# A hybrid decoder trunk: three engines' head-group loops written out, and five tile loads moved ahead of copies

### Which function is being tuned?

```python
def dilated_attn_mixer(x, kv_bufs, p0, w_in, w_out):
    h = jnp.einsum('btd,de->bte', x, w_in)          # D -> (3*3+1)*D
    ...
    for g, (window, dil) in enumerate(GROUPS):
        q, k, v = qkv[:, :, g, 0], qkv[:, :, g, 1], qkv[:, :, g, 2]
        k_ctx = k if kv_bufs is None else jnp.concatenate([kv_bufs[g][:, :, 0], k], axis=1)
        v_ctx = v if kv_bufs is None else jnp.concatenate([kv_bufs[g][:, :, 1], v], axis=1)
        new_kv.append(jnp.stack([k_ctx[:, -keep:], v_ctx[:, -keep:]], axis=2))
        o, lse = dilated_group_attn(q, k_ctx, v_ctx, p0, window, dil, qb)
    ...
    wgt = jax.nn.softmax(jnp.stack(lses, axis=2), axis=2)
    o = jnp.einsum('btgh,btghe->bthe', wgt, o)
    return jnp.einsum('bte,ed->btd', o * jax.nn.silu(z), w_out), new_kv
```

### What was edited?

SyncE's program stays a loop; in each group the loads of the first five tiles of that group's sample attention are issued in the last unit of the group, ahead of that unit's copies, and no longer in the first units of the next. The programs of TensorE, ScalarE and VectorE run the same groups from a Python loop, so that the instructions of groups 1 to 3 are written out. GpSimd's program is unchanged.

```diff
@@ load_group (SyncE)
                     if not first:
-                        for t in range(STEP_AT[m], STEP_AT[m + 1]):
+                        for t in range(max(STEP_AT[m], RING), STEP_AT[m + 1]):
                             load_tile(hg - 1, t)
+                    if m == U_HG - 1:
+                        for t in range(RING):
+                            load_tile(hg, t)
 
                     if i == U_CH - 1:
                         copy_rows(0, hg * 2 + ch, 0)
@@ behind SyncE's loop
-            for t in range(TILES_HG + LAND):
+            for t in range(RING, TILES_HG + LAND):
                 load_tile(HG - 1, t)
@@ TensorE
-            with pe.Fori(1, HG) as hg:
+            for hg in range(1, HG):
                 group(hg, False)
@@ ScalarE
-            with act.Fori(1, HG) as hg:
+            for hg in range(1, HG):
                 group(hg, False)
@@ VectorE
-            with dve.Fori(1, HG) as hg:
+            for hg in range(1, HG):
                 group(hg, False)
```

### What does the profiler show before the change?

How to read it: one execution, slowest core, us unless ns; L and a number is a source line. 1 busy time by engine, 2 the same in 40 slices (tenths; PEclk the granted TensorE clock), 3 DMA queues, 4 the chain that set the end, 5 groups by cost and what they waited for, 6 DMA issues and landing times.

```text
span 1246.8 us, 28276 instructions
## 1 busy us (share of the span) xinstructions
PE 1129.0 (91%) x11628; PEld 1009.2 (81%) x11628; DVE 507.3 (41%) x1447; ACT 402.3 (32%) x689; POOL 419.4 (34%) x205
## 2 busy tenths in 40 slices
PE   7999984698799998999998799999799999968996
PEld 7999963597798997998887799798699888856656
DVE  5999996755404005034104131400503321172324
ACT  4444444422524233224224132322322322331122
POOL 3899980534532331231322132123023213322200
PEclk9999997699899999999999899999799999989998
DMA  9998789699999899789879678987967978998662
GB/s 326 379 339 293 282 276 308 225 339 360 329 361 353 297 357 351 255 292 322 310 244 371 214 262 330 323 291 273 337 215 274 327 287 285 327 341 317 245 249 94
DMA packets 68084, 372.71 MB, mean 299 GB/s; under 512 B 12528, under 2 KB 14960, under 8 KB 65264
## 3 DMA queue, kind: packets, MB, share of 16 engines
q1 hardware_dynamic: 67952, 370.87, 83.6%
HBM read 353.22 MB, written 192.21 MB: 437 GB/s over the span
## 4 chain that ended last, share of the span: by engine, by line
PE 59%; DVE 18%; issue 12%; DMA 4%; POOL 4%; ACT 2%; SPq 0%; DVEq 0%; POOLq 0%; ACTq 0%
PE pairA L463 10%; PE pairB L463 10%; PE pairA L464 9%; PE pairB L464 9%; DVE pairD L1215 4%; DMA ring<-k_tiles 4%; PE pairC L585 4%; POOL w_lo L1099 4%; DVE pairC L1215 3%; DVE res L1235 2%; PE pairD L538 2%; PE pairC L538 2%; PE pairA L780 2%; PE pairB L780 2%; DVE res L1247 1%
## 5 line engine op out<-in xcount | busy, mean ns | idle before, releaser
L1099 POOL TENSOR_TENSOR w_lo<-landing,w_hi 128x1024 fp32r<-128x1024 f32 x120 | 289.6, 2413 | 686.4 <-ACT w_hi L859 686.4
L859 ACT ACTIVATE w_hi<-landing 128x1024 fp32r<-128x1024 f32 x120 | 127.2, 1060 | 182.9 <-PE pairB L464 67.8
L463 PE MATMUL pairA<-act_hi,w_hi 128*128 128x288 f32 x416 | 129.3, 311 | 37.2 <-issue 14.4
L463 PE MATMUL pairB<-act_hi,w_hi 128*128 128x288 f32 x416 | 126.3, 304 | 2.8 <-DVE u_in L1195 1.3
L464 PE MATMUL pairA<-act_hi,w_hi 128*128 128x288 f32 x416 | 125.3, 301 | 0.0
L464 PE MATMUL pairA<-act_lo,w_hi 128*128 128x288 f32 x416 | 125.2, 301 | 0.0
L464 PE MATMUL pairA<-act_hi,w_lo 128*128 128x288 f32 x416 | 125.2, 301 | 0.0
L463 PE MATMUL pairA<-act_hi,w_lo 128*128 128x288 f32 x416 | 124.4, 299 | 0.0
L463 PE MATMUL pairA<-act_lo,w_hi 128*128 128x288 f32 x416 | 124.4, 299 | 0.0
L464 PE MATMUL pairB<-act_hi,w_lo 128*128 128x288 f32 x416 | 123.5, 297 | 0.0
L464 PE MATMUL pairB<-act_hi,w_hi 128*128 128x288 f32 x416 | 123.3, 296 | 0.0
(11 more groups left out here) (305 smaller groups left out, 2339.7 us busy)
## 6 DMA issues: line engine op xcount, KB each, us to landing
kept<-cache SPq DMA_DIRECT2D x64, 2040.0 KB, 16.0
landing<-w_units SPq DMA_DIRECT2D x120, 512.0 KB, 6.5
ring<-k_tiles SPq DMA_DIRECT2D x104, 512.0 KB, 5.8
ring<-v_tiles SPq DMA_DIRECT2D x104, 512.0 KB, 5.5
kept<-cache SPq DMA_DIRECT2D x16, 2016.0 KB, 20.4
kept<-cache SPq DMA_DIRECT2D x8, 960.0 KB, 14.2
kv_new<-kT SPq DMA_DIRECT2D x24, 288.0 KB, 2.2
kv_new<-vT SPq DMA_DIRECT2D x24, 288.0 KB, 8.8
```

The costliest lines, as they stand in the source:

```text
L463: pe.matmul(tok(at, 0, SPLIT), lhs, x[:, k, 0:SPLIT], start=first, stop=last)
L859: act.activation(w_hi[:, m % 2, :], landing[:, m % LAND, :], ACT.Copy).then_inc(hi_done, 1)
L1099: return pool.tensor_tensor(dst, src, hi.bitcast(F32), ALU.subtract)
```

### How long did it take before?

| what | value |
|---|---|
| time, median of 3 runs | 1246.91 us (1246.26 to 1254.79) |
| the profiled execution: its time, its span | 1248.59 us, 1246.8 us |
| TensorE busy (matmul) | 1129.0 us, 91% |
| VectorE, ScalarE, GpSimd busy | 507.3, 402.3, 419.4 us |
| DMA, mean over the span | 299 GB/s, 372.71 MB |
| a tile load (`ring<-k_tiles`), issue to landing, median | 5.8 us |
| a weight load (`landing<-w_units`), issue to landing, median | 6.5 us |

### What happened to the run time?

The kernel now needs 1.4% less time.

The kernel went from 1250.68 to 1232.19 us (medians of four runs each; 1246.26 to 1254.79 before, 1227.95 to 1236.86 after). The ratio is 0.9861, with a 95% interval of 0.9829 to 0.9894. A second comparison, on another occasion, gave 1247.05 to 1235.32 us, ratio 0.991 (0.9882 to 0.9939). Both intervals lie clear of 1; the gain is between 0.6% and 1.7%. The profiled execution took 1232.21 us, with a span of 1230.4 us, 16.4 us under the one before.

A forecast was written before the change was run, and what follows sets the result against it. TensorE was taken as the limit in the looped groups, so its idle places count: 1247 less 19 (jumps and slow matmuls), 7 (tail) and 2 (first start), plus 2 for late copies, gives 1221 us, between 1211 and 1234.

The forecast's parts named there:

- The stalls themselves: At TensorE's two jumps back between looped groups, the first projection matmul waits only for issue; all 14.4 us should go.
- The slower matmuls behind a stall: Behind each jump some 24 matmuls take 0.11 us extra; removing this gains about 5 us for two jumps.
- The loads at the looped groups' starts: At the two middle borders early loads matter only by stopping a tile wait from replacing the jump.
- the first looped group's start: Where the first looped group begins, up to 2 us should go through the early loads.
- The tail: Behind the last group, key tiles no longer wait for a first load: 7 us off, against perhaps 2 us given back.
- the ready tiles: Behind the last group, five tiles in the ring leave only tiles 5 and 6 to wait for: 7 us off.
- 2 us back for the copies: Some 7 MB of copies per group, issued later, run into the tail's loads: perhaps 2 us given back.
- the price of the next loads: In the tail, the loads of tiles 5 and 6 need 5.8 us from a free slot.
- The danger named: Fetching TensorE's long program behind busy DMA queues was the stall; it returns in straight-line code, late copies eat tail's gain: 1250 us.

### Why was the prediction right in its direction and too large in its size?

**The main cause of the measured outcome** is that TensorE no longer jumps back over the long body of its loop. Before, the first projection matmul of the second and third looped group stood for 8.5 and 5.9 us with nothing to wait for; after, it follows the work before it at once. From the last transpose ahead of such a border to the last of the 48 projection matmuls behind it TensorE took 17.7 and 15.3 us before, together 20.3 us more than the 6.4 us that each takes in the changed kernel. With the early loads alone both stalls stayed (7.8 and 9.2 us) and the stretches took 17.0 and 18.4 us; the kernel took 1248.05 us against 1252.2. With the loops written out and the loads left as they were the stretches took 6.4 us and the kernel 1241.25 us against 1252.2. With each of TensorE's groups in a loop of one turn, all branches there and only the long jump back gone, they took 6.4 us and the kernel 1239.5 us against 1252.2. With TensorE alone written out, ScalarE and VectorE still looping, they took 6.4 us as well and the kernel 1240.9 us against 1252.2.

The times alone would not have shown it: the last three ratios (0.9908, 0.9908, 0.9905) are no different from the second measurement of the whole change (0.991), and the first (0.986) is a little better. The same work in the traces separates them.

The Trainium skill, page "Runtime: NRT & Kernel Launch", section "Instruction fetch mechanics", says that prefetch is sequential and that a taken branch to a target outside the small window makes the engine wait for a DMA of the target. The traces agree: 5.9 to 9.2 us a jump here, none for branches without the jump. In each of the four stalls two packets of 16 KB of an instruction queue (q8) ran, and they ended 1.8 to 2.6 us ahead of the first matmul. That queue moved 92 packets in the two kernels where TensorE jumps back and 87 in the six traces where it does not.

**The stalls themselves: 14 us forecast, right.** All 14.4 us left the trace.

**The slower matmuls behind a stall: 5 us forecast, 5.9 us measured, right.** The granted clock at the two borders rose from 0.74 and 0.62 to 1.00, and the matmuls that had come every 0.24 us came every 0.13 us.

**The loads at the looped groups' starts: they keep a tile wait away, right, but not wholly.** Without the early loads tile waits of about 2 us stood at each border, with a clock of 0.91 and 0.92, and the looped groups ended 6.0 us later. With them waits of 1.5 and 1.3 us remained, for the first tile that did not fit in the five slots, and cost 3.2 us together with the slower matmuls behind them; the prediction had put them at nothing. They come from the copies that the change issues later: with each group's last copies left out they were gone. At the first looped group's start up to 2 us were forecast and 2.6 us measured. In the middle of the second looped group a stall of issue of 1.2 us, which the trace before does not have, cost 2.6 us with the matmuls behind it; no term stood for that. Jumps, clock and first start together were put at 21 us; up to the end of the looped groups 17.7 us were measured.

**The tail: 7 us off for the ready tiles and 2 us back for the copies, and here the prediction failed.** The tail begins with the first key tiles of the last group's sample attention, between the last prompt matmul and the output projection. That stretch took 15.6 us before and 14.6 us after, 1.0 us less. The step that failed is the price of the next loads, which were put at 5.8 us each from a free slot. The load of the sixth tile, the first that was not issued early, took over 11 us, as the copies, issued behind the early loads and not ahead of them, filled the DMA engines (busy share 1.02 from 1074 to 1084 us); the last of them landed at 1095.2 us and the sixth tile at 1097.9 us. Without those copies the same stretch took 7.6 us, the sixth tile was in within 4.3 us, and the kernel was 8.6 us faster. The 2 us for the copies should have been 7 in the tail, which is all that the ready tiles could bring, and 3 more at the two borders. The rest of the kernel was 2.3 us longer in the trace than before; that is not put down to the copies, as it was no shorter without them.

**The danger named, that the fetching of TensorE's program behind busy DMA queues makes a stall come back in the straight line,** was there in part. In the tail it was not new: 4.0 us before, 4.3 and 4.0 us after, amid dense small matmuls, and none with the late copies left out. The prediction had the 4.0 us in its trace and took it for part of the wait for the first tile. Before, that wait hid it; with the tiles ready, it came to the surface. The 1.2 us in the middle of the second looped group did come in: they were 1.1 to 2.6 us, at the same matmuls, in all six traces without the jump back. But with the early loads alone, where TensorE still loops, 1.4 us stood in that group too, so the written-out code is not shown to be their cause.

**The size.** Forecast was a gain of 26 us; the medians give 18.5 us and, the second time, 11.7 us, the two traces 16.4 us. The time of 1232.19 us lies in the stated range of 1211 to 1234 us, close to its upper end, and that is partly luck: the second comparison's 1235.32 us lies above it.

What stays open: why the early loads alone gained 4 us when its trace places only 2.6 us of them, and why the stretch behind the start of the output projection was 127.9 us in the trace before and 130.2 to 134.6 us in all others. The jumps of ScalarE and VectorE cost TensorE nothing at the borders (6.4 us with and without them); whether they cost anything elsewhere, the times do not say.

### What carries over to other kernels?

When an engine on the critical path waits for nothing at the first instruction of a loop's turn, count the jump back as the suspect, price it with the slow matmuls behind it, and write the loop out on that engine first. Where the effect is near the noise of the times, measure the same stretch of work in every trace, from one named instruction to another. Loads moved ahead of copies help only if the loads that follow do not then queue behind those copies: ask for each load of the next batch, too, what lies in front of it. A stall that sits beneath a longer wait is not removed with the wait; it has to be in the sum.

### What did the runs show of the hardware?

- TensorE can stand with nothing to wait for in straight-line code while bulk copies fill the DMA engines: 2.6 to 5.4 us in six traces, 4.3 us in the changed kernel's, in the first small matmuls of the tail (32 weight columns each, 16 of them started within some 0.25 us), and no such stall once the copies in flight were left out. That it waits for instructions is inferred: in each of the six traces a packet of 16 KB of the instruction queue q8 ended 1.0 to 1.5 us ahead of the first matmul behind it. With the copies in flight but TensorE held for 6.6 us by its first tile anyway, in the kernel with the loops written out and the loads as before, no such stall stood. DMA share in the 10 us ahead was 1.02 with the copies and 0.01 without. These are the windows of the changed kernel and of the one without late copies:

```profile
1074.00:1084.00 10.00, 7.72 (x139) 5.94 (x136) 8.51 (x31) 5.83 (x16) 0.00 (x0) 1.00 1.02 365
```

```profile
1074.00:1084.00 10.00, 7.80 (x142) 6.02 (x138) 8.49 (x31) 5.83 (x15) 0.00 (x0) 1.00 0.01 2
```

- The same 512 KB load took under 4.3 us on DMA engines that had been idle until shortly before (share 0.01 from 1074 to 1084 us) and over 11 us behind 7 MB of copies; its median over the kernel is 5.9 us.
- A loop of one turn, with its compare, its branches and its register addresses, cost nothing at the borders that the trace shows on TensorE (6.4 us for the stretch, with it and without); a jump back over the long body cost a stall of 5.9 to 9.2 us, and 8.9 to 12.0 us with the matmuls at the lower granted clock behind it. ScalarE's and VectorE's jumps back cost TensorE nothing there.
